# Two small tiles of the second attention move from ahead of x's parts in SBUF to behind them

**Profiler page.** The page is one execution under the profiler, slowest core; times in us unless marked ns, Lnnn a source line. Parts: engine busy times, 40 slices in busy tenths (PEclk is TensorE's granted clock), DMA queues, the critical chain, the costliest instruction groups (busy, mean ns, idle before and its releaser), DMA issues. The chain is left out here.

```text
span 2508.3 us, 34680 instructions
## 1 busy us (share of the span) xinstructions
PE 2416.2 (96%) x13819; PEld 2053.2 (82%) x13819; DVE 1751.4 (70%) x2029; ACT 1421.1 (57%) x1629; POOL 137.5 (5%) x177
## 2 busy tenths in 40 slices
PE   7999899999999999998999999999999999999998
PEld 6797699879777998787998888888888888888886
DVE  4466655544675555576545578898899888988988
ACT  5544544463455445334434547777777777777776
POOL 0102200010120000060000000000000000000000
PEclk9999999999999999899999989999999999999999
DMA  8342555434334555405556239999999999999997
GB/s 293 107 168 101 176 178 191 176 135 140 133 136 176 195 182 139 92 1 195 175 186 209 85 118 339 366 367 366 364 365 363 356 352 366 360 355 353 367 357 251
DMA packets 392784, 585.54 MB, mean 233 GB/s; under 512 B 21232, under 2 KB 286896, under 8 KB 392496
## 3 DMA queue, kind: packets, MB, share of 16 engines
q1 hardware_dynamic: 392624, 583.33, 68.5%
HBM read 579.09 MB, written 4.19 MB: 233 GB/s over the span
## 5 line engine op out<-in xcount | busy, mean ns | idle before, releaser
L3588 DVE TENSOR_TENSOR moe_low<-ring,moe_high 128x2048 fp32r<-128x2048 f32 x288 | 658.7, 2290 | 96.0 <-ACT moe_high L3544 92.0
L3544 ACT CAST moe_high<-ring 128x2048 fp32r<-128x2048 f32 x288 | 548.9, 1910 | 143.7 <-PE bank L3472 72.3
L3472 PE MATMUL bank<-moe_high,moe_xh 128*128 128x512 f32 x896 | 243.4, 393 | 1.0 <-PEq L3186 1.0
L3472 PE MATMUL bank<-moe_low,moe_xh 128*128 128x512 f32 x896 | 241.2, 391 | 0.0
L3472 PE MATMUL bank<-moe_high,moe_xl 128*128 128x512 f32 x896 | 240.9, 391 | 0.0
L3472 PEld LDWEIGHTS bank<-moe_high,moe_xh 128*128 128x128 f32 x896 | 168.1, 188 | 38.5 <-issue 1.1
L3472 PEld LDWEIGHTS bank<-moe_high,moe_xl 128*128 128x128 f32 x896 | 168.3, 188 | 37.2
L3472 PEld LDWEIGHTS bank<-moe_low,moe_xh 128*128 128x128 f32 x896 | 168.3, 188 | 36.7
L2132 DVE TENSOR_TENSOR chain_low<-ring,chain_high 128x2048 fp32r<-128x2048 f32 x48 | 110.0, 2292 | 119.2 <-ACT chain_high L2105 119.2
L2105 ACT CAST chain_high<-ring 128x2048 fp32r<-128x2048 f32 x44 | 84.0, 1909 | 143.6 <-PE bank L2076 109.6
L3478 PE MATMUL bank<-moe_high,moe_hh 128*128 128x512 f32 x444 | 127.4, 409 | 0.5 <-DVE moe_hl L3623 0.5
(11 more groups left out here) (545 smaller groups left out, 4922.1 us busy)
## 6 DMA issues: line engine op xcount, KB each, us to landing
ring<-in_moe_w_gate SPq DMA_DIRECT2D x199, 512.0 KB, 5.6
ring<-in_moe_w_up SPq DMA_DIRECT2D x199, 512.0 KB, 7.3
ring<-in_moe_w_down SPq DMA_DIRECT2D x95, 1024.0 KB, 7.7
ring<-in_w_in SPq DMA_DIRECT2D x21, 2048.0 KB, 8.1
ring<-in_w_down SPq DMA_DIRECT2D x14, 2048.0 KB, 7.8
ring<-in_w_up SPq DMA_DIRECT2D x10, 2048.0 KB, 8.1
xT<-in_moe_w_down SPq DMA_DIRECT2D x17, 1024.0 KB, 7.9
xT<-in_moe_w_gate SPq DMA_DIRECT2D x31, 512.0 KB, 5.7
```

Source lines behind the costliest of these rows:

```text
L3472: mm = pe.matmul(core.banks[i % 2][:], (xl if other_low else xh)[:, place(m), 4 * part + c, :], wt[:, c, :], start=(part == 0 and j == 0 a ...
L3544: act.copy(unit(high, u), ring.raw(u)).then_inc(s["weight_high"], 1)
L3588: dve.tensor_tensor(unit(low, u), ring.raw(u), unit(high, u), ALU.subtract)\
```

**Timings so far.**

| | before |
|---|---|
| median of 3 runs | 2510.0 us |
| the profiled execution, its own time | 2510.04 us |
| its span in the trace | 2508.3 us |
| granted TensorE clock, mean | 0.985 |
| TensorE matmuls busy | 2416.2 us (96%) |
| TensorE weight loads busy | 2053.2 us (82%) |
| VectorE busy | 1751.4 us (70%) |
| ScalarE busy | 1421.1 us (57%) |
| DMA, mean | 233 GB/s |

**Reference program.**

```python
# first block, twice
h = _rmsnorm(x, g_mix); proj = h @ w_in            # wide projection, then three attentions
x = x + y @ w_out
h2 = _rmsnorm(x, g_mlp)
x = x + jnp.square(jax.nn.relu(h2 @ w_up)) @ w_down
# second block, layer 0: gated delta net, then swiglu with 2,816 hidden
# second block, layer 1: windowed attention with sinks and a relative bias
proj = x @ w_in + b_in
bias = rel_bias[t5_bucket(jnp.maximum(dist, 0))]
# then 8 experts of 3,584 hidden
h = jax.nn.silu(xf @ w_gate[e]) * (xf @ w_up[e])
out = out + gates[:, e:e + 1] * (h @ w_down[e])
```

**Patch.**

`rel_bias` and `swa_vectors` are no longer allocated when the object `Band` is made but in `weight_ring`, after `x_high` and `x_low`. The order on the left becomes `upper_ring`, `x_high`, `x_low`, `rel_bias`, `swa_vectors`. `moe_left_room`, 176 floats (704 bytes) per partition that nothing uses, is entered ahead of the expert stage's tiles. No instruction is added or taken away.

```diff
@@ weight_ring
         with self.nc.sbuf_tensor("upper_ring", [P, SLOTS - KEPT, SLOT], F32) as ring, \
-                self.nc.sbuf_tensor("x_high", [P, KC, T], F32R) as high, self.nc.sbuf_tensor("x_low", [P, KC, T], F32R) as low:
+                self.nc.sbuf_tensor("x_high", [P, KC, T], F32R) as high, self.nc.sbuf_tensor("x_low", [P, KC, T], F32R) as low, \
+                self.nc.sbuf_tensor("rel_bias", [BUCKETS, SWA_HEADS], F32) as rel, \
+                self.nc.sbuf_tensor("swa_vectors", [P, 160], F32) as vectors:
             self.upper_ring, self.xh, self.xl = ring[:], high[:], low[:]
+            self.band.place(rel[:], vectors[:])
             yield
@@ Band
         self.rows = core.sbuf("band_rows", [SWA_HEADS, TRI])
-        self.rel = core.sbuf("rel_bias", [BUCKETS, SWA_HEADS])
-        small = core.sbuf("swa_vectors", [P, 160])
-        self.bq, self.bk, self.bv, self.sink = small[:, 0:8], small[:, 8:10], small[:, 16:144], small[:, 144:160]
...
+    def place(self, rel, small):
+        self.rel = rel
+        self.bq, self.bk, self.bv, self.sink = small[:, 0:8], small[:, 8:10], small[:, 16:144], small[:, 144:160]
@@ moe_stages
     with ExitStack() as memory:
+        memory.enter_context(nc.sbuf_tensor("moe_left_room", [P, 176], F32))
         for name, shape in (("xh", [P, 3, KC, CAP]),
```

**Estimate beforehand.** TensorE was taken to bound the kernel, busy for 2416.2 of 2508.3 us. A gain of about 3 us in the first layer's MLP gave 2510 - 3 = 2507 us, range 2488 to 2516.

**After the run.** The edit cost 1.0% of the run time.

The kernel after the change takes 2533.51 us in the median of five runs (2532.41 to 2535.18), against 2508.43 us (2505.12 to 2511.34) before. The ratio is 1.0104, with a 95% interval of 1.0093 to 1.0115: 25 us slower.

A forecast was written before the change was run, and what follows sets the result against it.

The forecast's parts named there:

- What bounds it: Whole kernel: TensorE sets the end, busy for 2416.2 of 2508.3 us, and passes a gain on.
- Who can feel it: Only matmuls pairing x's parts with split weights, some 5,400; the expert stage, roughly 1,000 us, cannot.
- if the new distance frees them all, 768 x 4.4 ns = 3.4 us are won: First layer's MLP: its 768 256-column matmuls go from 117.5 to 113 ns each, a gain of 3.4 us.
- The way to the other side: About 4,650 matmuls with x's parts slow by 4.4 ns, about 20 us, to 2530 us; slower by over 0.2%: chance 0.25.
- The bound of 35 us on a gain: Matmuls with x's parts: 5,400 x 6.4 ns = 35 us at most won, if 113 ns hold a collision; 2475 us.
- the residue above 106.7 ns: Per 256-column matmul: 6.4 ns of the 113 ns beyond 106.7 ns at 2.4 GHz, possibly x's read colliding with weight load.

The follow-up runs named there:

- the first kernel with another distance in each stage: The kernel before with 448, 384, 64, 320, 256 and 128 unused bytes at the right end, one number per stage, moving the weight parts: 2525.35 us, one run.

**Why the prediction was wrong.**

Main cause. The change moves x's parts, the split input tiles `x_high` and `x_low`, so that the split weights start 256 bytes behind them (modulo 512) instead of 64. At that distance every 256-column matmul that streams one of them while the other is loaded takes 120 ns instead of 113.5 or 117.5. There are 4,752 of these; their busy time rose from 670.2 to 693.8 us, 23.6 us, in traces whose spans differ by 22.5 us. With x's parts alone put back to 64 bytes from the weights the kernel took 2506.6 us beside 2506.2 us for the kernel before. With x left in place and the weights alone moved to a distance of 256 it took 2529.4 us. A distance of 0, tried in two further kernels with one trace of each, gave the same 120 ns, so as far as was seen it is the distance modulo 256 that matters.

- **What bounds it: right.** The forecast said that TensorE passes any change of its pace on to the end. TensorE's busy time rose by 23.8 us and the span by 22.5 us.
- **Who can feel it: right but for one part.** It limited the effect to matmuls that pair x's parts with split weights, some 5,400, and left the expert stage out. The costliest group of the expert stage stayed at 243.4 us. Of the 5,424 matmuls, the 672 with 512 columns did not slow (198.5 to 196.9 us).
- **The step that failed: "if the new distance frees them all, 768 x 4.4 ns = 3.4 us are won".** The forecast saw 117.5 ns in the first layer's MLP and 113 in the second's, at equal addresses, and took the slower pace as something that a new distance would lift. But another execution of the same kernel has the two layers the other way round (0.91 us for eight in the first, 0.94 in the second), so the 117.5 ns was one of two paces that the old distance allows. The trace of before held a sign of it: its second layer's MLP starts at 117.5 ns as well (eight matmuls from 805.52 to 806.46 us) and is at 113 only from 823 us on. That pace said nothing about the new distance, and the new one has a third, 120 ns, that no row of the kernel before showed. The sign was a guess, and the range, which ended at 2516 us, was drawn around the guess and left out the forecast's own way to 2530 us.
- **The way to the other side: close in time, in part by luck.** The forecast named 2530 us, should the new distance make all matmuls with x's parts as slow as those of the first layer's MLP, 4.4 ns each on 4,650. What happened is that kind of loss, at another price and on another count. The 4,650 are the 5,400 less the 768 that were slow already, with the 672 of 512 columns still in; without those 3,984 are left, and 4.4 ns on each would have been 17.5 us. The price was too low: it is about 6.5 ns where the old pace was 113.5 and 2.5 ns where it was 117.5, 23.6 us / 4,752 = 5.0 ns on average. It should have carried more than one chance in four: the rows showed that the pace can vary with nothing in the program changed, and nothing that favoured one sign.
- **The bound of 35 us on a gain** rested on the residue above 106.7 ns being a collision. No distance that was tried brought the pace under 113 ns, so no part of that residue was won.

The Trainium skill, page "SBUF — State Buffer", section "Who interferes with whom", gives TensorE two independent read ports, one for the moving operand and one for LDWEIGHTS, and says that "PE and ACT never wait on anyone". The latter is about other engines, and no run here bears on it. With the ports being independent the runs do not agree: the same instructions took 113.5 to 120 ns according to the distance between those two operands, and the measurement decides. What inside SBUF or TensorE costs the time was not seen in any trace; only the dependence on the distance was.

Left open: with both the weights and x moved, so that the distance is 64 again, the kernel took 2517.4 us (2513.7 to 2519.7 in five runs) and not 2506.2, as the kernel before beside it (2503.4 to 2510.8 in 14). By the traces, whose spans differ by 9.5 us, some 3 us of that belong to the products of the hidden parts, from which the weights had also moved, and some 6 us to the first products of the MLPs and the swiglu, which ran at 117.5 ns throughout. Why these showed the slower of the two paces more often than in the kernel before was not settled, and nor was what picks the pace at all. Only distances that are multiples of 64 bytes were tried.

**What to carry to other kernels.**

Where a kernel streams matmul after matmul and waits for nothing, as this one, the addresses of the two operands can be part of its speed: read the pace from the starts in the timeline, not from the length of one. In this kernel operands whose starts are equal modulo 256 were the worst at 256 columns (120 ns), 64 bytes of offset the best (113.5), and a small tile put in or out ahead of one of them moves that offset. A pace that differs between two stages with equal addresses should be looked up in a second trace before it is taken as something that can be won.

**What the runs showed of the hardware that was not expected.**

The pace of a 256-column matmul here follows the distance between its two operands, with a period of 256 bytes as far as was seen: 120 ns at 0 and 256, about 119 at 128 and 384, 117.5 at 192 and 448 when x is streamed, 113.5 at best at 64 and 320. It is not symmetric between the roles: at 192 and 448 the matmuls that stream the weights and load x ran at 113.5 ns, those that stream x and load the weights at 117.5.

At 64 bytes there are two paces, about 4 ns apart, and a stage keeps one for many microseconds, mostly to its end; the same program had them differently in two executions. For 768 matmuls in one MLP that is 3 us, a good part of the scatter of the kernel's own runs (2503.4 to 2510.8 us in 14).

With 512 columns the effect is smaller, and the order of the distances is another. The MLPs' second product, which streams the weights and loads the hidden parts, ran at about 229 ns in the kernel before (distance of the weights from the hidden parts 64) and at 320, at about 227.5 at 0 and 256, about 232 at 384, and about 234 at 192 and 448. The timeline of the first kernel with another distance in each stage, in the swiglu at 448:

```profile
1223.44 0.63 PE L2089 MATMUL bank<-chain_ffn_high,mlp_hl 128*128 128x512 f32 x2
1223.91 0.63 PE L2089 MATMUL bank<-chain_ffn_low,mlp_hh 128*128 128x512 f32 x2
1224.38 0.63 PE L2089 MATMUL bank<-chain_ffn_high,mlp_hh 128*128 128x512 f32 x2
1224.85 0.63 PE L2089 MATMUL bank<-chain_ffn_high,mlp_hl 128*128 128x512 f32 x2
```

Two take 0.47 us there, 234 ns each in the mean of the stage. In the kernel with the weights alone at 256, where they are 256 from the hidden parts too, four of them take 0.91 us:

```profile
849.59 1.07 PE L2089 MATMUL bank<-chain_high,mlp_hh 128*128 128x512 f32 x4
850.50 1.07 PE L2089 MATMUL bank<-chain_high,mlp_hl 128*128 128x512 f32 x4
851.41 0.84 PE L2089 MATMUL bank<-chain_low,mlp_hh 128*128 128x512 f32 x3
```

So the distance that is worst for 256 columns was the best, by a little, for 512.
